# Later issue of cached keys and values in the sample attention of a hybrid decoder layer

### What is the reference?

```python
def fox_sample(q, k, v, logf, cache_k, cache_v, cache_logf, page_table):   # 8 samples, 8 queries, 256 cached rows each
    k_all = jnp.concatenate([cache_k[page_table].reshape(db, past, N_HEADS, HEAD_DIM).astype(k.dtype), k], axis=1)
    v_all = jnp.concatenate([cache_v[page_table].reshape(db, past, N_HEADS, HEAD_DIM).astype(v.dtype), v], axis=1)
    ...
    sc = jnp.einsum('bqhd,bkhd->bhqk', q, k_all).astype(jnp.float32) * scale
    ...
    p = jax.nn.softmax(jnp.where(mask, sc + bias, -jnp.inf), axis=-1)
    return jnp.einsum('bhqk,bkhd->bqhd', p.astype(v_all.dtype), v_all)

def mixer(h, ...):
    ...
    merged = jax.nn.sigmoid(g_a) * y_rnn + jax.nn.sigmoid(g_b) * y_attn
    return merged @ lw['w_out'], (k, v, logf, conv_state, h_last)

def trunk_layer(x, c, lw, ...):
    ...
    x = x + gt1 * rms_norm(out, lw['g_mix_post'])
    h = rms_norm(x, lw['g_ffn_pre']) * (1.0 + sc2) + sh2
    f = moe(h, ...)              # top 4 of 32 experts, each 1024 -> 2 x 1024 -> 1024
```

### What was edited?

The order of SyncE's loads is changed; no load is added, removed or resized. The values of sample 1 move from ahead of chunk 23 to behind chunk 24, the keys of sample 3 move from ahead of chunk 24 to behind the values of sample 1, and from there on the keys of sample b + 2 follow the values of sample b, where it was the keys of sample b + 3.

```diff
             keys_in(0)
             keys_in(1)
             values_in(0)
-            values_in(1)
             chunk(23)
             chunk(25)
-            keys_in(2)
-            keys_in(3)
-            chunk(24)
-            keys_in(4)
-            for b in range(2, DB):
-                values_in(b)
-                if b + 3 < DB:
-                    keys_in(b + 3)
+            for b in range(DB):
+                if b >= 1:
+                    values_in(b)
+                if b + 2 < DB:
+                    keys_in(b + 2)
+                if b == 0:
+                    chunk(24)
```

### Where does the old version spend its time?

One profiled execution on the slowest core, in us unless ns is written; L12 is line 12 of the kernel. 1 busy time (PEld: TensorE's weight loads), 2 busy tenths in 40 slices (PEclk: granted clock), 3 DMA queues, 4 the chain that ended last, 5 costly groups with the idle time before them and its releaser, 6 DMA issues.

```text
span 1379.7 us, 15518 instructions
## 1 busy us (share of the span) xinstructions
PE 1307.7 (95%) x6186; PEld 583.7 (42%) x6186; DVE 355.8 (26%) x750; ACT 207.8 (15%) x475; POOL 38.6 (3%) x79
## 2 busy tenths in 40 slices
PE   5999999989989999999999999999999999999896
PEld 2655466655454434334343343434434343343332
DVE  2643325656443112102012110212201022020112
ACT  2124324411221101101110010101101010010101
POOL 1100011010020000000000000000000000000000
PEclk9999999989979999999999999999999999999999
DMA  9846485779665999999999999999999999999993
GB/s 349 278 168 255 165 313 139 206 222 258 207 266 198 414 428 429 427 428 425 429 427 427 428 428 426 427 427 421 427 428 428 427 416 428 429 426 427 428 428 130
DMA packets 71903, 491.05 MB, mean 356 GB/s; under 512 B 11813, under 2 KB 24861, under 8 KB 44052
## 3 DMA queue, kind: packets, MB, share of 16 engines
q1 hardware_dynamic: 68564, 480.86, 86.1%
q0 software_dynamic: 3264, 9.13, 2.4%
HBM read 484.77 MB, written 5.18 MB: 355 GB/s over the span
## 4 chain that ended last, share of the span: by engine, by line
PE 59%; DMA 35%; DVE 3%; issue 1%; SPq 1%; ACT 0%; DVEq 0%; ACTq 0%
DMA ring<-in_w_gate_up_dram 33%; PE bank L1936 24%; PE bank L1622 8%; PE bank L1648 5%; PE bank L1777 2%; PE bank L1924 2%; PE bank L1994 2%; PE bank L1610 2%; PE bank L1496 2%; PE bank L1562 1%; DMA ring<-in_w_in_dram 1%; PE bank L1900 1%; PE bank L2022 1%; PE bank L1927 1%; PE bank L1752 1%
## 5 line engine op out<-in xcount | busy, mean ns | idle before, releaser
L1936 PE MATMUL bank<-ring,work 128*64 128x512 f32 x1984 | 439.9, 597 | 14.3 <-DMA ring<-in_w_gate_up_dram 8.5
L1936 PEld LDWEIGHTS bank<-ring,work 128*64 128x64 f32 x1984 | 155.8, 137 | 284.3 <-issue 284.3
L1936 PE MATMUL bank<-ring,hT 128*64 128x512 f32 x896 | 202.8, 599 | 12.1 <-DMA ring<-in_w_gate_up_dram 11.8
L1439 DVE TENSOR_TENSOR gbT<-gbT,bank 128x512 f32<-128x512 f32 x80 | 55.0, 688 | 436.4 <-PE bank L1927 301.3
L1936 PEld LDWEIGHTS bank<-ring,hT 128*64 128x64 f32 x896 | 68.3, 137 | 143.8 <-issue 143.8
L1622 PE MATMUL bank<-hT,ring 128*128 128x320 f32 x384 | 105.8, 435 | 2.0 <-DMA ring<-in_w_in_dram 2.0
L1395 DVE TENSOR_SCALAR work<-bank 128x512 f32<-128x512 f32 x32 | 22.0, 686 | 317.5 <-PE bank L1936 297.0
L1622 PEld LDWEIGHTS bank<-hT,ring 128*128 128x128 f32 x384 | 72.0, 190 | 36.6 <-issue 4.5
L1648 PE MATMUL bank<-hT,ring 128*128 128x320 f32 x256 | 76.0, 447 | 0.2 <-ACT gaT L700 0.2
L1924 PE MATMUL bank<-work 128*128 128x512 f32 x128 | 67.8, 631 | 0.0
L837 ACT ACTIVATE work<-bank 128x320 f32<-128x320 f32 x15 | 6.6, 437 | 393.7 <-PE bank L1496 393.7
(11 more groups left out here) (375 smaller groups left out, 918.2 us busy)
## 6 DMA issues: line engine op xcount, KB each, us to landing
ring<-in_w_gate_up_dram SPq DMA_DIRECT2D x128, 2048.0 KB, 16.2
ring<-in_w_down_dram SPq DMA_DIRECT2D x64, 2048.0 KB, 17.3
ring<-in_w_ada_dram SPq DMA_DIRECT2D x12, 2048.0 KB, 10.3
ring<-in_w_in_dram SPq DMA_DIRECT2D x12, 2048.0 KB, 11.2
ring<-in_cache_k_dram SPq DMA_DIRECT2D x64, 128.0 KB, 4.2
ring<-in_cache_v_dram SPq DMA_DIRECT2D x16, 512.0 KB, 5.4
ring<-in_w_out_dram SPq DMA_DIRECT2D x2, 2048.0 KB, 10.5
out_dram<-tok POOLq DMA_DIRECT2D x2, 1024.0 KB, 8.1
```

The lines of the kernel that those rows point to most:

```text
L1439: TTo(piece(gbf, i), piece(gbf, i), B[6 + n % 2][:, :], ALU.add).then_inc(s["scatter_read"], 1)
L1936: last = mm(bank[CAP * x:CAP * x + CAP, :], lhsT[:, CAP * x:CAP * x + CAP], rhs(x), start=start, stop=stop)
```

### How long did it take before?

| what | value |
|---|---|
| time, median of 3 | 1387.71 us (1381.79 to 1388.94) |
| the profiled execution: its time, its span | 1381.79 us, 1379.7 us |
| TensorE busy in the span | 1307.7 us (95%) |
| VectorE, ScalarE busy | 355.8 us (26%), 207.8 us (15%) |
| bytes moved, mean rate | 491.05 MB, 356 GB/s |
| chain that ended last | TensorE 59%, DMA 35%, VectorE 3% |
| keys of the cache, 64 loads of 128 KB | 4.2 us from issue to landing |
| values of the cache, 16 loads of 512 KB | 5.4 us from issue to landing |

### What happened to the run time?

New time over old: 1.015, so slower.

The kernel became slower: median 1406.91 us against 1386.18 us before, ratio 1.015 (95% interval 1.0118 to 1.0182), about 21 us. The profiled execution after the change took 1403.37 us with a span of 1401.2 us, 21.5 us more than the span before. In this table the step from one sample to the next is read at the start of `svalues(b)` on TensorE, from the timelines of both kernels.

What follows compares the result with a forecast made beforehand. The prediction took TensorE as the bound where the change acts. A wait of 3.2 us plus 1 us for the clock made about 4 us over 1387.7, so 1391.5 us, with 1384 to 1400 as range.

Steps and rivals of the forecast that it cites:

- where the first pause is and what makes it: Scores of sample 3: its keys, behind w_out and values, land at 317 to 322 us; values of sample 1 in time.
- the wait itself: At the scores of sample 3, wanted at 318.25 us, TensorE waits 1 to 5.5 us, as an estimate 3.2.
- the clock: A pause of TensorE can lower its clock; half of the 2.5 us seen before was taken, 1 us.
- the strongest way to the other side: Wait 5.5 us, slow clock 5 us more, giving 1398 us; slower by more than 0.5% had chance 0.32.
- the delay does not grow: Later steps of the sample loop owe 2 MB per 8.9 us, 7.8 us of transfer at 270 GB/s.
- nothing is earned back: The first w_gate_up load, at 370.54 us, is released by the sample loop; the expert stage behind it simply starts later.

### Why was the prediction wrong?

The main cause of the measured 21 us is that two sets of keys land after VectorE wants them, and VectorE, working in order, then holds up TensorE twice: its steps grow by 11.3 us at the scores of sample 3 and by 10.1 us around the first output projection, waits of 6.48 and 7.47 us and slow clock behind them. Keys 3 are late because 3 MB now go out ahead of them; keys 6 are late because they go out only 6.6 us before VectorE reaches them, just as other loads fill the transfer engines. Each part of the change run by itself makes one of the two: putting only the values of sample 1 and the keys of sample 3 behind the w_out chunk cost 9 us (1393.4 against 1384.3 us), letting only the keys from sample 4 on follow two samples ahead instead of three cost 11 us (1395.4 us).

**Right: where the first pause is and what makes it.** The prediction said that the keys of sample 3, behind 2 MB of w_out and 1 MB of values, would land at 317 to 322 us, and that the values of sample 1 would still be in time. VectorE could begin to turn (transpose) the keys at 322.7 us, with the w_out chunk issued 1.5 us later than before, so 18.0 us after it, at the end of the 13.5 to 18.3 us given. With those keys back ahead of the chunk and the values left behind it, the first pause was gone and the kernel took 1395.5 us, 11.2 us over the kernel before.

**Wrong in size: the wait itself.** It was forecast at 1 to 5.5 us, as an estimate 3.2, and measured 6.48 us. About 2 us of the miss are the landing: the estimate divided 4.2 MB by a middle rate. But between the issue of the chunk and the landing of the keys 5.47 MB moved, as the transfers of 304 to 323 us show:

```profile
DMA packets 3026, 5.47 MB, mean 288 GB/s; under 512 B 230, under 2 KB 1499, under 8 KB 3024
```

The other 1.3 MB are the values of sample 2 and the first keys of sample 4, issued at 314.24 and 316.46 us, which moved before the last piece of keys 3 had landed. So bytes issued behind a load had moved before the load itself was done. The remaining 1.3 us of the miss are VectorE's: from the turn's start to the scores 3.6 us passed, of which the sum had the turn's 2.3. The scores also need the copies of the queries of sample 3, which stand behind the turn in VectorE's program and ended at 326.24 us, 0.1 us before the scores began:

```profile
325.41 0.83 DVE L1134 COPY work<-qT 32x64 f32<-32x64 f32 x4
```

**Wrong in size: the clock.** It was taken at 1 us, about half of the 2.5 us that five microseconds at half clock cost in the kernel before. The step with the pause is 11.3 us longer and the wait is 6.5 us of that; the other 4.8 us is TensorE working again before its clock was back (granted 0.50 up to 333 us, 0.67 as the mean of the next five): the 16 matmuls of the next gate projection, for one, took 6.78 us instead of 4.47 us. The page TensorE: Matmul & The Clock Gate of the Trainium skill, section What's actually happening, says that the throttled clock is the default and that activity releases it; the trace agrees: 0.50 was granted from 323 to 333 us, while TensorE stood and then worked again, and 1.00 from 338 us on. The forecast named a wait of 5.5 us and 5 us of slow clock, 10.5 us together, as the strongest way to the other side. For the first pause alone about that came: 11.3 us in the trace, 9.1 us by the times with that part of the change alone.

**Wrong in kind: "the delay does not grow".** This is the step that put the time outside the range. The prediction compared 2 MB per step at 270 GB/s, 7.8 us, with a step of 8.9 us and found the rate sufficient. A rate does not say when a load may start. With keys two samples ahead, keys 6 stand in SyncE's program behind the values of sample 4, and those wait for `sfold(2)`, the step of TensorE that frees their buffer. So they go out from 345.5 to 350.2 us and VectorE reaches their turn at 352.1 us: issue and landing have 6.6 us, of which issuing takes 4.6. In the kernel before, where keys ran three ahead, keys 6 went out at 324.47 us and were turned at 339.21 us with no wait (from the timelines of SyncE and VectorE):

```profile
324.47 5.38 SPq L431 DMA_DIRECT2D ring<-in_cache_k_dram  x8
...
339.21 2.30 DVE L1142 STREAM_TRANSPOSE work<-ring 128x2048 f32<-128x2048 f32 x1
```

With the keys three ahead again and the first pause left in, the kernel had no second pause and took 1393.4 us, inside the range.

The prediction also counted the keys and values only. At the end of the last gate projection GpSimd loads 1.5 MB of gains, just into that gap:

```profile
347.65 0.58 POOL L602 DMA_DIRECT2D xT<-gain_prompt  x1 [60.52 <-PE bank L1646]
348.22 0.55 POOL L603 DMA_DIRECT2D hT<-gain_prompt  x1
```

In the transfers of 353 to 358 us of the changed kernel (queue: packets, MB, share of the 16 engines' time) they took more than the keys and values did:

```profile
q0 software_dynamic: 141, 0.99, 61.1%
q1 hardware_dynamic: 417, 0.43, 42.7%
```

The page DMA: Bandwidth & Descriptors of the Trainium skill, section Queues, rings and completion order, says that each transfer engine takes turns between the queues that have work, a packet at a time. The trace agrees in so far as both queues were served in the same 5 us; the turns themselves no run here shows. Holding back 1 MB of these gains cut the wait for keys 6 from 8.8 to 6.05 us and the kernel's time to 1400.2 us. The 512 KB of gain 1 and the values and keys issued behind keys 6 were still sharing in that run. How much of the last 6 us is sharing and how much is the late issue alone was not separated. The runs do hold a measure of a short lead with no gains in flight: with only the later keys moved, keys 5 went out 6.0 us before VectorE reached them, against 6.6 us for keys 6 in the changed kernel, and came 2.33 us late, which cost TensorE 1.0 us:

```profile
334.39 2.31 DVE L1141 STREAM_TRANSPOSE work<-ring 128x2048 f32<-128x2048 f32 x1 [2.33 <-DMA ring<-in_cache_k_dram]
```

In the same run keys 6 had a lead of 7.7 us, with the gains in flight, and came 7.05 us late. This points to the short lead as what makes the keys open to delay, and to the other traffic as what makes most of the delay. Neither made a pause of this size alone: with keys three ahead the gains cost no wait.

**Right: nothing is earned back.** The prediction let the experts' part simply start later. The first expert load went out 22.9 us later, the first expert matmul came 21.5 us later, and the span ended 21.5 us later. So 1.4 us came back ahead of the first expert matmul and nothing behind it.

### What carries over to other kernels?

Check a load that is moved in an in-order issue program for its lead, not only for its rate: write down when the wait ahead of it is released, how long its issue and landing take, and when the first reader reaches it, and do this for every later step whose distance changes, not only for the first. Add to the bytes what other queues issue in that gap, and what the same queue issues behind it. And look at what stands behind the reader in its engine's program: here VectorE's late turn of keys stopped an output projection that never reads a key. A pause of 6 to 7 us on a busy TensorE should be priced with the slow clock behind it: here 4.8 us on top of a wait of 6.48 us, 3.5 us on top of 6.13 us in the run with the gains held back, and 2.6 us on top of 7.47 us at the second pause.

### What did the runs show of the hardware that was not expected?

A key piece of 128 KB, 4.2 us from issue to landing as the median of the kernel before, took 11.3 us when the gains, the next values and the next keys were in flight with it (last piece issued at 349.62 us, keys turned at 360.91 us). With 1 MB of the gains held back the last issued piece of keys 6 took 8.5 us.

The rate went with what was being loaded, at transfer engines that were full both times: in the changed kernel 403 GB/s from 308 to 313 us, when mostly w_out and values moved, and 229 GB/s from 314.9 to 319.7 us, when nearly all packets were key pieces of under 2 KB.

The price of the slow clock behind pauses of like length differed: in the changed kernel, with only the values of sample 1 and the keys of sample 3 moved, and with the gains held back, after pauses of 6.48, 6.2 and 6.1 us the next gate projection of 16 matmuls took 6.78, 6.68 and 5.50 us, against 4.47 us at full clock.
